# A second read of the paged latents in quarters, turned by VectorE, with three engines issuing the transfers

## The edit

Each page of latents is read twice. One read, as before and now issued by GpSimd, brings it untransposed for the context matmuls, into a ring of two sequences. The other brings it in quarters of 64 channels, each to 32 partitions, in pieces of 256 bytes, two quarters issued by SyncE and two by ScalarE, four pairs of pages ahead. VectorE turns two pages in one instruction, by blocks of 32 by 32, straight into `cT`; TensorE's transposes of latents and ScalarE's copies out of PSUM are gone. The channels lie in another order in `cT`, and `w_uk` is loaded in that order. The first sums for GpSimd's powers are handed over at page 6 of a sequence in place of page 3.

```diff
--- before.py
+++ after.py
@@ -955,7 +955,8 @@
...
-    W = 3
+    W = 4
+    NB = NPAGE // 2
...
@@ -969,7 +970,7 @@
...
-        lat.append(c.sb("lat2", [P, NPAGE, LC])[:, :, :])
+        lq = [c.sb(f"lat_quarters{r}", [P, 2, 4, LORA // 4]) for r in range(W)]
...
@@ -1030,16 +1031,26 @@
...
-        lat_in = [[c.sem(f"s_lat_in{p}_{g}") for g in range(NG)] for p in range(W)]
+        lat_in = [c.sem(f"s_lat_in{p}") for p in range(2)]
+        lq_in = [c.sem(f"s_lq_in{r}") for r in range(W)]
...
+
+        def page_of(eng, b, n):
+            return eng.value_load(table[0:1, b * NPAGE + n:b * NPAGE + n + 1], min_val=0, max_val=NPHYS - 1)
+
+        def quarter_of(page, i):
+            return a["cache_latent"][0][bass.ds(page, 1)].rearrange("o (g s) (i c) -> i (o s) g c", g=4, i=4)[i]
+
...
-                sp.dma_start(w_uk[:, :, :], a["w_uk"][0].rearrange("(k p) h n -> p k (h n)", p=P)).then_inc(S["w_in"], 16)
+                for i in range(4):
+                    sp.dma_start(w_uk[i * 32:(i + 1) * 32, :, :],
+                                 a["w_uk"][0].rearrange("(i k q) h n -> i q k (h n)", i=4, k=KL)[i]).then_inc(S["w_in"], 16)
...
                 def late_weights(f):
                     at = LATE_COLUMNS[f]
@@ -1048,46 +1059,43 @@
...
                 sp.wait_ge(S["table_in"], 16)
-                def page_of(b, n):
-                    return sp.value_load(table[0:1, b * NPAGE + n:b * NPAGE + n + 1], min_val=0, max_val=NPHYS - 1)
-
-                def latent(b, n, page):
-                    sp.dma_start(lat[b % W][:, n, 0:LORA], a["cache_latent"][0][bass.ds(page, 1)].rearrange("o s c -> (o s) c")).then_inc(lat_in[b % W][n // 4], 16)
-
-                def rope(b, n, page):
-                    sp.dma_start(krp[b % 2][:, n, :], a["cache_krope"][0][bass.ds(page, 1)].rearrange("o s c -> (o s) c")).then_inc(kr_in[b % 2], 16)
+                def quarters(t):
+                    b, j = divmod(t, NB)
+                    if j == 0 and b >= 2:
+                        sp.wait_ge(S["rot_ready"], b - 1)
+                        sp.wait_ge(S["kr_sq"], b - 1)
+                    for n in (2 * j, 2 * j + 1):
+                        page = page_of(sp, b, n)
+                        for i in range(2):
+                            sp.dma_start(lq[t % W][i * 32:(i + 1) * 32, n % 2, :, :], quarter_of(page, i)).then_inc(lq_in[t % W], 16)
+                        sp.dma_start(krp[b % 2][:, n, :], a["cache_krope"][0][bass.ds(page, 1)].rearrange("o s c -> (o s) c")).then_inc(kr_in[b % 2], 16)
                 def memory(b):
+                    if b >= 2:
+                        sp.wait_ge(S["mkT_psum"], b - 1)
                     sp.dma_start(mk[b % 2][:, :, :], a["cache_mem_k"][0][b].rearrange("(j p) h d -> p j (h d)", p=P)).then_inc(mk_in[b % 2], 16)
                     if b >= 2:
                         sp.wait_ge(S["ctx_psum"], b - 1)
                     sp.dma_start(newb[0:1, b % 2, 0:LORA], keep.ckv[b:b + 1, :]).then_inc(new_in[b % 2], 16)
                     sp.dma_start(mvs[b % 2][:, :, :], a["cache_mem_v"][0][b].rearrange("(j p) h d -> p j (h d)", p=P)).then_inc(mv_in[b % 2], 16)
-                for n in range(NPAGE):
-                    latent(0, n, page_of(0, n))
-                    if n == 3:
...
-                        sp.wait_ge(S["cleared"], 1)
+                quarters(0)
+                quarters(1)
...
+                quarters(2)
+                quarters(3)
+                sp.wait_ge(S["cleared"], 1)
+                for t in range(NB * DB):
+                    sp.wait_ge(S["cT_ready"], t + 1)
+                    if t + W < NB * DB:
+                        quarters(t + W)
+                    if t % NB == 3:
+                        memory(t // NB)
+                    if t == NB:
                         sp.dma_start(w_uv[:, :, :], a["w_uv"][0].rearrange("(k p) h n -> p k (h n)", p=P)).then_inc(S["uv_in"], 16)
-                for n in range(NPAGE):
-                    rope(0, n, page_of(0, n))
-                memory(0)
-                sp.wait_ge(S["fill_psum"], 3)
...
-                for b in range(1, DB):
-                    if b >= W:
-                        sp.wait_ge(S["ctx_psum"], b - W + 1)
-                    if b >= 2:
-                        sp.wait_ge(S["rot_ready"], b - 1)
-                        sp.wait_ge(S["kr_sq"], b - 1)
-                        sp.wait_ge(S["mkT_psum"], b - 1)
-                    for n in range(NPAGE):
-                        page = page_of(b, n)
-                        latent(b, n, page)
-                        rope(b, n, page)
-                    memory(b)
+                        sp.wait_ge(S["fill_psum"], 3)
...
                 sp.wait_ge(S["fill_psum"], 6)
...
                 sp.wait_ge(S["fill_psum"], 9)
@@ -1106,9 +1114,19 @@
...
-                pool.wait_ge(S["cleared"], 9)
+                pool.wait_ge(S["cleared"], 8)
+                pool.wait_ge(S["table_in"], 16)
+
+                def latent(b, n):
+                    page = page_of(pool, b, n)
+                    pool.dma_start(lat[b % 2][:, n, 0:LORA], a["cache_latent"][0][bass.ds(page, 1)].rearrange("o s c -> (o s) c")).then_inc(lat_in[b % 2], 16)
+
                 for b in range(DB):
+                    if b >= 2:
+                        pool.wait_ge(S["ctx_psum"], b - 1)
                     for g in range(NG):
+                        for n in range(4 * g, 4 * g + 4):
+                            latent(b, n)
                         pool.wait_ge(S["n_ready"], NG * b + g + 1)
                         if g == 0 and b >= 2:
@@ -1127,6 +1145,18 @@
...
+                def other_quarters(t):
+                    b, j = divmod(t, NB)
+                    if t >= W:
+                        act.wait_ge(S["cT_ready"], t - W + 1)
+                    for n in (2 * j, 2 * j + 1):
+                        page = page_of(act, b, n)
+                        for i in range(2, 4):
+                            act.dma_start(lq[t % W][i * 32:(i + 1) * 32, n % 2, :, :], quarter_of(page, i)).then_inc(lq_in[t % W], 16)
+
+                act.wait_ge(S["table_in"], 16)
+                for t in range(3):
+                    other_quarters(t)
...
@@ -1138,16 +1168,9 @@
...
-                act.wait_ge(S["cleared"], 9)
+                act.wait_ge(S["cleared"], 8)
...
-
-                def take(b, g):
-                    act.wait_ge(S["cT_psum"], NG * b + g + 1)
-                    if b >= 2:
-                        act.wait_ge(S["q_psum"], b - 1)
-                    act.activation(cT[b % 2][:, :, 4 * g * P:4 * (g + 1) * P].rearrange("p k (n q) -> p n k q", n=4), pT[:, :].rearrange("p (n k q) -> p n k q", n=4, k=KL),
-                                   ACT.Copy).then_inc(S["cT_ready"], 1)
...
                     act.wait_ge(kr_in[b % 2], 16 * NPAGE * (b // 2 + 1))
@@ -1168,20 +1191,18 @@
...
+                other_quarters(3)
                 fill_take(2)
                 fill_take(3)
-                take(0, 0)
+                other_quarters(4)
                 for b in range(DB):
                     for n in range(NPAGE):
-                        g = n // 4
                         act.wait_ge(S["kn_psum"], NPAGE * b + n + 1)
                         act.wait_ge(S["ss_ready"], max(0, NPAGE * b + n - 1))
                         act.activation(sq[n % 2][:, :, :], heads(pK[n % 2][:, :], NHEAD), ACT.Square).then_inc(S["sq_ready"], 1)
-                        if n % 4 == 1 and g + 1 < NG:
-                            take(b, g + 1)
-                        if n == 13 and b + 1 < DB:
-                            take(b + 1, 0)
-                        if n == (2 if b else 9):
+                        if n % 2 and NB * b + n // 2 + 5 < NB * DB:
+                            other_quarters(NB * b + n // 2 + 5)
+                        if n == (4 if b else 7):
                             rope_squares(b)
                         if n == 4 and b >= 1:
...
@@ -1239,6 +1260,16 @@
...
+                def turn(t):
+                    b, j = divmod(t, NB)
+                    v.wait_ge(lq_in[t % W], 128 * (t // W + 1))
+                    if t == 0:
+                        v.wait_ge(S["set_d"], 4)
+                    if b >= 2:
+                        v.wait_ge(S["q_psum"], b - 1)
+                    v.transpose(cT[b % 2][:, :, 2 * j * P:2 * (j + 1) * P].rearrange("p k (x s) -> p x k s", s=32),
+                                lq[t % W][:, :, :, :].rearrange("p n g (k q) -> p (n g) k q", k=KL)).then_inc(S["cT_ready"], 1)
+
...
@@ -1304,6 +1335,8 @@
...
+                for t in range(3):
+                    turn(t)
                 for b in range(DB):
                     for n in range(NPAGE):
                         if b >= 2 and n == 0:
@@ -1313,7 +1346,9 @@
                         v.tensor_reduce(ssk[b % 2][:, n % 4, n // 4, :], sq[n % 2][:, :, :], AX.X, ALU.add).then_inc(S["ss_ready"], 1)
                         if b >= 1 and n == 2:
                             scale(b - 1)
```

(75 more changed lines are left out.)

## What the kernel has to compute

```python
def mla_keys(c_kv, k_rope, pos, w_uk, g_k_mla):
    k_nope = jnp.einsum('...lc,chd->...lhd', c_kv, w_uk)
    ...
    k = rms_norm(jnp.concatenate([k_nope, k_r], axis=-1), g_k_mla)
    return jnp.concatenate([k[..., :QK_NOPE], apply_rope(k[..., QK_NOPE:], pos)], axis=-1)

def attend_latent(q, k, c_kv, qpos, kpos, w_uv):
    s = jnp.einsum('...qhd,...khd->...hqk', q, k).astype(jnp.float32) * MLA_SCALE
    ...
    p = jax.nn.softmax(s, axis=-1).astype(c_kv.dtype)
    ctx = jnp.einsum('...hqk,...kc->...qhc', p, c_kv)
    return jnp.einsum('...qhc,chv->...qhv', ctx, w_uv)

def mla_sample(q, c_new, kr_new, cache_latent, cache_krope, layer, page_table, w_uk, g_k_mla, w_uv):
    ...
    def one_seq(args):
        q_b, pt, c_b, kr_b = args
        c_all = jnp.concatenate([cache_latent[layer, pt].reshape(past_len, KV_LORA), c_b], axis=0)
        kr_all = jnp.concatenate([cache_krope[layer, pt].reshape(past_len, QK_ROPE), kr_b], axis=0)
        k = mla_keys(c_all, kr_all, kpos, w_uk, g_k_mla)
        return attend_latent(q_b, k, c_all, qpos, kpos, w_uv)
```

## Where the time went without the edit

| what | us |
|---|---|
| median of 3 runs (2620.84 to 2622.55) | 2620.87 |
| the profiled execution | 2621.16 |
| its span in the trace | 2619.3 |
| pages' key matmuls of the sample stage, first to last start | 733.0 to 1061.4 |

### Its profile

One profiled execution on the slowest core, in us unless ns is written; L12 is line 12 of the kernel. 1 busy time (PEld: TensorE's weight loads), 2 busy tenths in 40 slices (PEclk: granted clock), 3 DMA queues, 4 the chain that ended last, 5 costly groups with the idle time before them and its releaser, 6 DMA issues. The chain is left out here.

```text
span 2619.3 us, 35201 instructions
## 1 busy us (share of the span) xinstructions
PE 2487.0 (95%) x12240; PEld 1665.7 (64%) x12240; DVE 1044.1 (40%) x2287; ACT 594.9 (23%) x1177; POOL 786.2 (30%) x590
## 2 busy tenths in 40 slices
PE   6999999999899999989999899889999999999995
PEld 3566666665645555556666655547777777787774
DVE  3223334544434444169952246433233333322220
ACT  2222333333233434110021111101112221121111
POOL 1000000000035455210000025435555666655542
PEclk9999999999899999999999999999999999999998
DMA  7111111010242221171112341077999999999996
GB/s 266 48 42 43 43 43 40 30 38 25 76 111 81 80 80 51 36 212 45 37 54 62 106 158 50 1 263 247 287 293 329 329 327 323 324 340 365 369 367 193
DMA packets 206451, 406.88 MB, mean 155 GB/s; under 512 B 55915, under 2 KB 135072, under 8 KB 189804
## 3 DMA queue, kind: packets, MB, share of 16 engines
q1 hardware_dynamic: 168884, 314.39, 34.9%
q0 software_dynamic: 29856, 78.51, 12.0%
q10 hardware_dynamic: 7536, 11.73, 1.2%
HBM read 343.53 MB, written 72.83 MB: 159 GB/s over the span
## 5 line engine op out<-in xcount | busy, mean ns | idle before, releaser
L2418 POOL DMA_INDIRECT mergedT<-tokens_normed,gather_rows x308 | 313.1, 1017 | 121.7 <-issue 96.6
L2612 PEld LDWEIGHTS pGe<-xT,we_g 128*128 128x128 f32 x2048 | 272.7, 191 | 46.6 <-issue 24.2
L2612 PE MATMUL pGe<-xT,we_g 128*128 128x160 f32 (+2 forms) x2048 | 286.0, 298 | 9.1 <-DVE xT L2524 9.0
L2612 PE MATMUL pUe<-xT,we_u 128*128 128x160 f32 (+2 forms) x2048 | 280.3, 295 | 0.0
L2612 PEld LDWEIGHTS pUe<-xT,we_u 128*128 128x128 f32 x2048 | 273.6, 191 | 0.0
L2524 DVE STREAM_TRANSPOSE xT<-mergedT 128x1280 f32<-128x1280 f32 (+2 forms) x64 | 154.3, 2412 | 266.0 <-DMA mergedT<-tokens_normed,gather_rows 266.0
L1403 PE MATMUL pKs<-ws_uk,cTs 128*128 128x512 f32 x512 | 234.4, 600 | 1.2 <-issue 1.2
L1116 POOL TENSOR_TENSOR rk<-ssk,half 128x32 f32<-128x32 f32 x32 | 173.3, 5427 | 191.7 <-DVE ssk L1245 191.7
L2622 PE MATMUL pYe<-we_d,h_e 128*128 128x512 f32 x512 | 230.1, 593 | 0.0
L2438 POOL DMA_INDIRECT sums<-mergedT,add_rows x64 | 103.9, 1624 | 269.5 <-issue 97.7
L2478 ACT ACTIVATE mergedT<-pYe,wc 128x512 f32<-128x512 f32 x128 | 88.0, 687 | 414.7 <-PE pYe L2622 414.7
(11 more groups left out here) (422 smaller groups left out, 3259.1 us busy)
## 6 DMA issues: line engine op xcount, KB each, us to landing
we_g<-in_w_e_gate SPq DMA_DIRECT2D x64, 1024.0 KB, 7.1
we_u<-in_w_e_up SPq DMA_DIRECT2D x64, 1024.0 KB, 11.7
we_d<-in_w_e_down SPq DMA_DIRECT2D x64, 1024.0 KB, 16.3
mergedT<-in_cache_latent SPq DMA_DIRECT2D x96, 128.0 KB, 2.1
raw_columns<-fill_out SPq DMA_DIRECT2D x48, 172.0 KB, 1.8
first_w<-in_w_in SPq DMA_DIRECT2D x12, 512.0 KB, 5.2
branch_w<-in_w_in SPq DMA_DIRECT2D x10, 512.0 KB, 4.8
mergedT<-tokens_normed,gather_rows POOLq DMA_INDIRECT x308
```

Source lines behind the costliest of these rows:

```text
L2418: pool.indirect_dma_start(out=xg[v % 2][:, g, :], out_offset=None, in_=quarter, in_offset=bass.IndirectOffsetOnAxis(ap=gi[v % W][:, g:g + ...
L2612: mm = pe.matmul(dst[p][:, f * CAP:f * CAP + n], w[r][:, k, f * P:(f + 1) * P], xT[p][:, k, 0:n], start=k == 0, stop=k == KD - 1)
```

## Timing with the edit

Change in run time: +1.9%.

The kernel takes 2672.45 us with the change (median of 4 runs, 2668.05 to 2674.42), against 2621.48 us before (one run more than in the table ahead of the prediction): a ratio of 1.0192 with a 95% interval of 1.0174 to 1.0209, 51 us slower. It lies above the predicted range, which ended at 2668 us; the forecast was 2647.

A forecast was written before the change was run, and what follows sets the result against it. It took GpSimd's powers and latents to replace TensorE as the limit: 44.8 us a sequence, 3.6 above 41.2, 29 us over eight, less about 3 at the stage's ends, so 26 us slower: 2647 us, range 2603 to 2668.

The forecast's parts named there:

- the mechanism on which it rested: Paged-cache stage: GpSimd's powers wait behind latent transfers, delaying VectorE's scaling and TensorE; sequence 44.8 us, 3.6 above 41.2.
- The 3 us that the prediction let come back at the stage's start and end: Paged-cache stage's start and end: about 3 us regained, leaving 26 of 29 us slower.
- GpSimd paces every sequence: Paged-cache stage: GpSimd's four powers and the latents between them set each sequence's length, 42.5 to 47 us.
- 10 + 21.6 + 12 x 1.1 = 44.8 us: One sequence on GpSimd: 10 us before the first power, four powers of 5.41 us, 12 latents at 1.1 us.
- The 10 us that it estimated from the scaling to the first power: Each sequence: some 10 us from VectorE's scaling to GpSimd's next first power, for pages and rope work between.
- 39 us a sequence: ScalarE: about 26 us issuing for 16 pages beside 16.91 us of work, less 4 us of evictions.
- its rival: Paged-cache stage: GpSimd issues in its powers' shadow, ScalarE paces, stage gains some 15 us, 2606 us; faster had chance 0.22.
- VectorE has room for the turning: Paged-cache stage: VectorE, busy 18.30 us a sequence, can take over turning the latents.
- a group of eight transposes at 1.20 us: TensorE, paged-cache stage: 32 groups removed, 1.20 us each, 38 us in all if TensorE stayed the limit.

## Afterwards

### Why the prediction had the direction right and the cause and size wrong

**The cause of the 51 us.** With the change TensorE, which had hardly had a gap in the stage, stands still twice in each of seven sequences, and half-clock stretches follow. One wait (3.3 us) is for the score maximum, behind VectorE's turning and rotary work; the other (1.6 us) is for the context copies, behind squares that ScalarE does late because it issues transfers between them. With the instructions that rotate the keys alone moved to page 14 the kernel took 2634.4 us in place of 2672.5; with ScalarE's transfers alone taken out, 2635.0; with both, 2601.9, below the 2621 of before. So the two together account for the whole loss and hide a gain of about 20 us. That gain was measured in a kernel that leaves out ScalarE's half of the second read; no run makes it with the whole read.

**The direction was luck.** The prediction gave 0.70 to slower, and slower came out, but the mechanism on which it rested did not set the pace of any later sequence.

**The account of one sequence closes.** From one scaling of VectorE to the next it lasts 47.91 us with the change and 39.32 with both causes taken out. Of the 8.59 us between, 5.03 are idle time of TensorE (5.65 against 0.62) and 3.56 are longer busy time (42.26 against 38.70) for as many matmuls, at a granted clock of 0.93 against 1.00. Before, it took 41.92 us: 2.6 came back, and the waits and the clock took 8.6. Over the stage, the six later sequences took 288.7 us in place of 248.8 and the one ahead of them 54.2 in place of 46.7, together 47.4 us. The 3 us that the prediction let come back at the stage's start and end did not come: the span lost 50.0 us, the stage 48.

**The step that failed: "GpSimd paces every sequence".** The prediction let GpSimd issue the latents between its four powers and so delay the scaling that TensorE waits for. It took a latent transfer of GpSimd at 0.9 us, from transfers of 512 KB in a later stage, added part of SyncE's 0.57 us for reading the page number, and came to a chain of 10 + 21.6 + 12 x 1.1 = 44.8 us. Here a latent costs 0.55 us with its page read, 12 of them 6.6 us, so the same sum is 38.2 us, less than the sequence. The 10 us that it estimated from the scaling to the first power were 11.3, the wait for the maximum among them; that changes little. GpSimd stood idle for 14.6 us before its first power, waiting for sums, and had the fourth ready more than 5 us early. With its latents moved behind the powers the time was 2669.8 us, no better than the change. The mechanism was real once: after the first sequence, whose sums start late, VectorE waited 8.4 us for a power. It had waited 4.0 us there before the change, so 4.4 us are the change's.

**The loss on ScalarE was summed and not followed.** The prediction summed ScalarE's issues and its work to 39 us a sequence, under the 41 of TensorE, and used it only as the pace of its rival. The measured sum is lower still: 12.61 us of work and eight blocks of about 2.58 us are 33 us of 47.91. The sum was the wrong question. Each block stands between two squares, VectorE's sum of the second one is late with it, and a copy that TensorE needs stands behind that sum. With as many transfers issued but a third of the packets on ScalarE's queue the time was 2668.5 us, so it is the issue time and not the data. The Trainium skill's page "DMA: Bandwidth & Descriptors" says, in "Issuing engines are not separate DMA queues", that issuing from several engines saves only the sequencer's time, which is usually small beside the transfer; in this case that time on a computing engine was worth 37 us.

**VectorE's place in the order was not priced at all.** "VectorE has room for the turning" is true of the sum (22.69 busy us of 47.91, one turn taking 0.70 us) and wrong for the chain: the rotary work of about 3.5 us moved from page 3 to page 5, right ahead of the maximum that TensorE's list asks for after page 7. With its five rotating instructions moved on to page 14, 38 us came back; the changed kernel with this work at page 3 was not run.

**The clock was left out.** A wait of 3.3 us and one of 1.6 us were each followed by some 3.5 us at a granted clock of 0.51, half speed (1.2 of 2.4 GHz). Two such stretches lengthen a sequence by about 3.4 us (0.07 of 47.91), so a wait here costs about 1.7 times its length (8.59 against 5.03 us), and 1.9 times over the six later sequences, whose clock is 0.91 (54.5 us more than with both causes taken out, 28.9 of them idle). The Trainium skill's page "TensorE: Matmul & The Clock Gate", section "Part 1: The HAM clock gate (the "warmup" mystery)", states that the gate follows how busy the engine has lately been and has these two levels; the trace agrees, with 1.00 before the waits and 0.51 after them.

**The gain was over-sized.** The prediction priced a group of eight transposes at 1.20 us, from their first weight load to the next work, 38 us in all. In the kernel before, with seven of the eight left out, the time fell by only 14 us (2607.8 against 2621.9). Full removal is worth about 2.6 us a sequence by 39.32 against 41.92 us, 21 us over eight, if nothing else in that kernel gained or lost. Part of the group's time overlaps its neighbours: in the trace before, two weight loads of a page that follows a group come together, with the third 0.54 us after the first, where loads inside a run of pages come 0.43 us apart, 0.86 for two; so 0.32 of the 1.20 us goes to the next page anyway. With seven of eight gone, TensorE's weight loads also waited longer for VectorE's maximum by key (9.4 us in all in place of 4.8). The rest of the difference stays open.

### What to carry to other kernels

When work moves off the engine that sets the pace, do not ask whether the receiving engines have room in sum; follow, for each result that the pacing engine waits for, what the change now puts ahead of it in the list of the engine that makes it. Issuing a transfer is work in that list (about 0.6 us each on ScalarE here, four at a time between two squares), and so is a block of vector work moved two pages later. Price a new wait of TensorE with the half-clock stretch that can follow, and price removed work by taking it out, not by its length in the timeline.

### What the runs showed of the hardware that was not expected

GpSimd issues a direct transfer of 128 KB, page read included, every 0.55 us, about as fast as SyncE's 0.52 us without the read, and the read that costs SyncE 0.57 us does not show there. VectorE turned 128 x 512 float32 values by 32 x 32 blocks, written with a stride, in 0.70 us, 1.4 ns a column. A wait does not always bring the clock down: with ScalarE's transfers taken out, one sequence with a wait of 2.94 us for the maximum took 41.96 us at a clock of 1.00, and its two neighbours, with the same wait of 2.94 us, 43.66 us each at 0.96 (the wait of the faster sequence, and then the faster one behind one of the two):

```profile
880.52 0.38 PE L1488 MATMUL pXs<-m,onesr 1*128 1x8 f32 x2 [2.94 <-DVE m L1300]
...
826.38:870.04 43.66, 40.32 (x182) 19.05 (x181) 22.79 (x56) 12.93 (x24) 30.52 (x20) 0.96 0.38 103
870.04:912.00 41.96, 38.63 (x182) 18.47 (x181) 22.78 (x55) 12.93 (x24) 30.52 (x20) 1.00 0.39 102
```

What decides between the two was not tried.
